# Gate projection of an encoder layer: B11 loaded earlier, stores of x1 transposed ahead of loads, VectorE's order at four places

## The chip, the cores and the metric

The kernel runs on one core of a Trainium2 chip. The metric is the device time of one execution in microseconds, the median of several runs. TensorE (PE in the rows) multiplies matrices, VectorE (DVE) and ScalarE (ACT) work on tiles in on-chip memory, GpSimd (POOL) takes a few subtractions, and SyncE (SP) issues every DMA. Each engine runs its own list of instructions in order; semaphores order the engines among each other.

## The reference

One post-norm encoder layer over 1024 tokens of width 1024, all in float32:

```
mix = neighborhood_attention(x, w_qkv, rpb, w_o)
x   = layer_norm(ALPHA * x + mix)                       # x1
hid = square(relu(x @ w_ff1))                           # 1024 -> 4096
ple = sigmoid(x @ w_gate) * (p @ w_proj)                # w_gate 1024 x 1024
out = layer_norm(ALPHA * x + hid @ w_ff2 + ple)
```

To keep float32 accuracy every operand is split into a high and a low part, and a product is three matmuls per block of 128: high by high, low by high, high by low.

## The kernel before, in words

The program has three stretches. `attention` computes attention pair by pair and ends with the output projection: eight tiles of 128 tokens ("projection tiles", t = 0 to 7). For each tile VectorE forms x1 by a layer norm, TensorE transposes it (`turn_x1`), ScalarE copies the transposed tile into `S.whole[q]`, q = 0 and 1 (`x1_high`), and SyncE stores both halves to the DRAM tensor `S.x1T` (`store_whole`, two DMAs of 256 KB in rows of 512 bytes). `S.whole` has one buffer for each q, so the copies of tile t wait until the stores of tile t - 1 have landed (semaphore `x1T_stored`, 32 for each tile).

`mlp` then does the gate projection and the two MLP matrices. Each is a product of 2 x 2 blocks in Strassen's manner, with seven block products instead of eight. For the gate these run in the order of `GATE_PRODUCTS` = 1, 2, 5, 3, 6, 7, 4, each over four token tiles of 12 matmuls, so 48 matmuls a product. The blocks of x1 transposed are the quarters B11, B12, B22 and B21, read back from `S.x1T` (B12 in two pieces: three tiles, and the last one), and the blocks of `w_gate` are `g11`, `g12`, `g21`, `g22`. Products 1 and 2 use x1 as it lies on the chip. Product 5 needs, for its tile t, the combination B12 - B11 (for t = 3: the last piece of B12, which is awaited together with B22): `x_sum(0, t)` on VectorE, `x_high(0, t)` on ScalarE, `x_low(0, t)` on VectorE. Its weights are `gs1 = g21 + g22` (`w_gate_sum(0)`), split by `gate_operand_high(2)` and `gate_operand_low(2)`. Product 3 uses `g12` after `w_gate_sum(1)` and `w_gate_sum(2)`, which need `g11` and `g12`; its low part is `gate_operand_low(3, g12)`. After product 5 VectorE takes its banks out (`gate_part(0, t)`), after products 6, 7 and 4 the sums (`gate_total(0, t)`, `(1, t)`, `(2, t)`). Product 4 adds into the same four banks, so its tile t waits for `gate_total(1, t)`, and that waits for the first eight stores of the sigmoid's results.

All orders are written by hand: the sequence of calls in each engine's list is the order on that engine. SyncE's list at the seam, from projection tile 7 on, is: store of x1 of tile 6, `store_whole(5)`; then (in `mlp`, behind a wait for VectorE's last read of the projection banks) load `g21`, load B11, load `g22`, `store_whole(6)`, a wait for `x1T_stored` of seven tiles, three tiles of B12, the store of x1 of tile 7, loads of `g11` and `g12`, `store_whole(7)`, a wait for `x1T_stored` of eight tiles, the rest of B12, and B22.

The first MLP matrix has 16 units of seven products in the order `UNIT_STEPS` = 1, 4, 5, 6, 2, 7, 3, where product 4 belongs to the unit before. In the last unit product 4 comes by itself behind product 3; it adds into the bank of product 7, so it waits until VectorE has taken that bank out (`plus(stage[:, A22, :], ...)`, L2454, recorded as L2383). The second matrix follows; its first product needs `w2_low(0)` (2048 elements a partition) and, tile by tile, `hid_low(0, t)`; `ahead(u + 1, 4)` is `hid_low(0, 3)` in the last unit.

## Time and profile before

| | |
|---|---|
| median of 3 runs | 1236.14 us (1236.06 to 1236.35) |
| profiled execution | 1236.08 us |
| its span, first to last instruction | 1234.3 us |
| mean granted TensorE clock | 0.997 of full speed |
| busy: TensorE / VectorE / ScalarE / GpSimd | 99% / 71% / 48% / 10% |
| gate projection, first matmul of product 5 to first matmul of the MLP | 557.09 to 616.30 us |
| first matmul of the second MLP matrix | 921.82 us |

A row of a timeline is a run of like instructions: start, length, engine, line, operation, output and inputs, count, and in brackets how long the engine stood idle before it and what released it. Several instructions of VectorE or of TensorE overlap by a little, so a run of n is shorter than n single lengths. A matmul of 128x512 is listed with 0.39 us, and the next one starts 0.227 us after it. The line is that of a helper where one records many operations. Rows of before have line numbers of the kernel before; the changed kernel's are 2 to 9 higher.

### The profile page before, as it was taken

The page shows a single profiled execution, that of the slowest core. Times are in us where ns is not written, and L with a number is a line of the kernel's source. Part 1 is how long each engine was busy: PE and PEld are TensorE (multiplying, and loading weights), DVE is VectorE, ACT ScalarE, POOL GpSimd, SP SyncE. Part 2 cuts the span into 40 slices and gives each one's busy share as a digit, 9 for nine tenths or more (in the row PEclk, how much of TensorE's full clock was granted, in tenths as well). Part 3 has the DMA queues.
Part 4 walks back from the last instruction along what each step waited for, and adds up shares of the span by engine and source line. Part 5 has one row for each costly group of instructions (what it writes and reads, how often), then busy time and mean ns, then how long its engine had stood idle before and what let it go on. Part 6 is the DMA issues. An engine that isn't in the chain of part 4 may idle for free.

```text
span 1234.3 us, 17903 instructions
## 1 busy us (share of the span) xinstructions
PE 1217.4 (99%) x5820; PEld 1020.6 (83%) x5820; DVE 877.7 (71%) x1732; ACT 593.5 (48%) x1145; POOL 128.1 (10%) x81
## 2 busy tenths in 40 slices
PE   9999999999999999999999999999999999999997
PEld 7888888888888788887788888888888888888886
DVE  3677677777777857748877776777754675588786
ACT  3565655655556933234444444444453433333671
POOL 0212222222123623200000000000000000000000
PEclk9999999999999999999999999999999999999999
DMA  8332223223233757565466565665669776768533
GB/s 218 78 75 73 57 72 88 54 57 84 52 96 100 268 158 221 170 236 191 162 230 208 187 241 181 216 215 182 235 230 361 279 272 246 241 238 307 200 105 102
DMA packets 162694, 215.61 MB, mean 175 GB/s; under 512 B 11456, under 2 KB 91200, under 8 KB 162240
## 3 DMA queue, kind: packets, MB, share of 16 engines
q1 hardware_dynamic: 162624, 214.72, 53.7%
q8 instruction: 39, 0.64, 0.2%
q14 instruction: 31, 0.25, 0.1%
HBM read 147.57 MB, written 58.90 MB: 167 GB/s over the span
## 4 chain that ended last, share of the span: by engine, by line
PE 88%; DVE 5%; issue 3%; DMA 2%; ACT 1%; SPq 1%; DVEq 0%; ACTq 0%
PE bank L2717 25%; PE bank L2685 24%; PE bank L1170 18%; PE bank L1317 7%; PE bank L1271 3%; PE bank L1250 3%; PE bank L1229 3%; PE bank L1205 2%; DMA x_transposed<-x_T_whole 2%; PE bank L2641 1%; PE bank L1184 1%; DVE x_T_B L2201 1%; DVE gate_operand L2176 1%; PE bank L1221 1%; DVE x_combination L2171 1%
## 5 line engine op out<-in xcount | busy, mean ns | idle before, releaser
L860 ACT ACTIVATE probabilities<-negated_scores,negated_max 128x384 f32<-128x384 f32 (+1 forms) x128 | 75.6, 591 | 136.2 <-DVE negated_max L1063 135.7
L1170 PE MATMUL bank<-act_T_hi,w_qkv_hi 128*128 128x512 f32 x336 | 133.7, 398 | 0.0
L1170 PE MATMUL bank<-act_T_lo,w_qkv_hi 128*128 128x512 f32 x336 | 133.6, 398 | 0.0
L1170 PE MATMUL bank<-act_T_hi,w_qkv_lo 128*128 128x512 f32 x336 | 131.9, 393 | 0.0
L2685 PE MATMUL bank<-x_combination,weight_parts 128*128 128x512 f32 x504 | 118.5, 389 | 0.0
L1044 DVE TENSOR_TENSOR prob_T_lo<-bank,prob_T_hi 128x256 fp32r<-128x256 f32 (+2 forms) x160 | 69.0, 448 | 60.1 <-ACT prob_T_hi L851 58.5
L2685 PEld LDWEIGHTS bank<-x_combination,weight_parts 128*128 128x128 f32 x504 | 94.6, 188 | 19.6
L740 POOL TENSOR_TENSOR w_qkv_lo<-weight_raw,w_qkv_hi 128x1024 fp32r<-128x1024 f32 x21 | 50.3, 2393 | 282.8 <-ACT w_qkv_hi L806 282.8
L2685 PE MATMUL bank<-act_T_hi,weight_parts 128*128 128x512 f32 x240 | 77.2, 389 | 0.0
L1072 DVE TENSOR_SCALAR probabilities<-probabilities,total_reciprocal 128x384 f32<-128x384 f32 (+1 forms) x128 | 73.5, 574 | 4.6
L2046 ACT ACTIVATE hidden_staging<-hidden_staging 128x512 f32<-128x512 f32 x48 | 30.3, 632 | 96.0 <-DVE hidden_staging L2383 96.0
L2717 PE MATMUL bank<-x_combination,hidden_parts_odd 128*128 128x512 f32 (+1 forms) x324 | 73.1, 381 | 0.0
L2717 PE MATMUL bank<-w_ff_parts,weight_parts_early 128*128 128x512 f32 x312 | 73.0, 389 | 0.0
L2717 PE MATMUL bank<-w_ff_parts,weight_parts 128*128 128x512 f32 x312 | 73.0, 389 | 0.0
L2717 PE MATMUL bank<-x_combination,weight_parts 128*128 128x512 f32 x312 | 73.0, 389 | 0.0
L1170 PEld LDWEIGHTS bank<-act_T_hi,w_qkv_hi 128*128 128x128 f32 x336 | 63.2, 188 | 10.7
L1170 PEld LDWEIGHTS bank<-act_T_hi,w_qkv_lo 128*128 128x128 f32 x336 | 63.2, 188 | 10.8
L1170 PEld LDWEIGHTS bank<-act_T_lo,w_qkv_hi 128*128 128x128 f32 x336 | 63.2, 188 | 9.7
L2717 PEld LDWEIGHTS bank<-x_combination,hidden_parts_odd 128*128 128x128 f32 x324 | 59.3, 188 | 11.8
L2717 PEld LDWEIGHTS bank<-w_ff_parts,weight_parts 128*128 128x128 f32 x312 | 58.6, 188 | 12.2
L2717 PEld LDWEIGHTS bank<-x_combination,weight_parts 128*128 128x128 f32 x312 | 58.6, 188 | 12.2
L2717 PEld LDWEIGHTS bank<-w_ff_parts,weight_parts_early 128*128 128x128 f32 x312 | 58.6, 188 | 12.2
(262 smaller groups left out, 2820.9 us busy)
## 6 DMA issues: line engine op xcount, KB each, us to landing
hidden_combinations<-hidden_staging SPq DMA_DIRECT2D x112, 256.0 KB, 2.7
w_ff_in<-in_w_ff SPq DMA_DIRECT2D x27, 1024.0 KB, 7.7
weight_raw<-in_w_ff SPq DMA_DIRECT2D x25, 1024.0 KB, 5.5
weight_raw<-hidden_combinations SPq DMA_DIRECT2D x14, 1024.0 KB, 5.5
hidden_in<-hidden_combinations SPq DMA_DIRECT2D x14, 1024.0 KB, 5.6
weight_raw<-in_na_w_qkv SPq DMA_DIRECT2D x21, 512.0 KB, 4.4
bias_in<-rpb_rows SPq DMA_DIRECT2D x256, 6.0 KB
attention_T<-out_T SPq DMA_DIRECT2D x8, 512.0 KB, 3.1
```

What stands on the lines that cost most here:

```text
L740: nc.gpsimd.tensor_tensor(w[1][:, slot, :, :], S.raw[:, raw, :].rearrange("p (k n) -> p k n", k=KC), w[0][:, slot, :, :].bitcast(F32), ALU ...
L860: nc.scalar.activation(prob[:, u % 4, 0:n], score[:, u % 2, 0:n], ACT.Exp, scale=-1.0, bias=nmax[:, u % 4:u % 4 + 1], accum_out=total[:, u ...
L1044: last = nc.vector.tensor_tensor(pT_part(pT[1], g, first, count), tile_ps[u % 2][:, at * P:(at + count) * P].rearrange("p (b q) -> p b q", ...
L1072: nc.vector.tensor_scalar(prob[:, u % 4, 0:n], prob[:, u % 4, 0:n], recip[:, u % 4:u % 4 + 1], None, ALU.mult).then_inc(prob_ready, 1)
L1170: mm = nc.tensor.matmul(proj_ps[gi % 2][:, :], w[wp][:, (par + kind) % 2, k, :], S.act[ap][:, k, t * HALF:(t + 1) * HALF], start=(i == 0), ...
L1229: mm = nc.tensor.transpose(tile_ps[u % 2][:, i * P:(i + 1) * P], prob[:, u % 4, i * P:(i + 1) * P], S.ident[:, :])
L1250: mm = nc.tensor.matmul(score_ps[u % 2][:, 0:P * len(keys)], q_st[:, par, h, g * P:(g + 1) * P], k_st[part][:, par, h, cols], start=(part ...
L1271: mm = nc.tensor.matmul(out_ps[b][:, (mine[0] - 4 * b) * P:(mine[-1] + 1 - 4 * b) * P], v_cat[:, par, k, h, :, :].rearrange("p a d -> p (a ...
L1317: mm = nc.tensor.matmul(S.ps[2 * par + h][:, :], tile(ap, k), wo(wp, k)[:, h * HALF:(h + 1) * HALF], start=(k == 0 and n == 0), stop=(k == ...
L2046: nc.scalar.activation(stage[:, q, :], stage[:, q, :], ACT.Relu).then_inc(relu_done, 1)
L2685: mm = nc.tensor.matmul(bank, w1_part(wp, u, p)[:, k, :], x_part(ap, p, k), start=(k == 0 and n == 0 and p in (1, 5, 6)), stop=(k == KH4 - ...
L2717: mm = nc.tensor.matmul(bank, hid_part(ap, n, t)[:, k, :], weights(wp)[:, k, :], start=(start and k == 0 and i == 0), stop=(stop and k == ...
```

## The change

1. The tensor of B11 is allocated in `build_program` at the same place, and its load moves from `mlp` into projection tile 7 of `attention`, ahead of the store of x1 of tile 6. There it waits for GpSimd's split of the last attention tile (`o_lo`, whose raw tile lies in that place) and for `x1T_stored` of four tiles.
2. `store_whole(6)` moves from behind the load of `g22` to the end of projection tile 7, and `store_whole(7)` from behind the loads of `g11` and `g12` to ahead of them.
3. VectorE: `gate_operand_low(3, g12)` goes ahead of `x_low(0, 3)`; `gate_total(1, 0)` ahead of `sums_1_3(0)`; in the last unit of the first MLP matrix `w2_low(0)` and `hid_low(0, 3)` go behind the sum that empties product 7's bank.

```diff
@@ build_program
+        S.x11 = nc.alloc_sbuf_tensor_at("x1_T_B11", [P, KC // 2, HALF], F32, offset=S.free_at + 56 * KB)[:, :, :]
@@ attention, sync: tile(t, par, nth)
+                if t == GROUPS - 1:
+                    sp.wait_ge(o_lo, GROUPS + 2)
+                    sp.wait_ge(S.x1T_stored, 32 * (GROUPS // 2))
+                    sp.dma_start(S.x11, S.x1T[0, 0]).then_inc(S.wo_in[0], 16)
                 store(t - 1, 1 - par)
                 if t >= 2:
                     store_whole(sp, S, t - 2)
+                if t == GROUPS - 1:
+                    store_whole(sp, S, t - 1)
@@ mlp, sync
             load_block(g21, 0, 1, S.ff_in[0])
-            sp.wait_ge(S.x1T_stored, 32 * PAIR_TILES)
-            sp.dma_start(x11[:, :, :], S.x1T[0, 0]).then_inc(S.wo_in[0], 16)
             load_block(g22_first, 1, 1, S.ff_in[1])
-            store_whole(sp, S, GROUPS - 2)
             sp.wait_ge(S.x1T_stored, 32 * (GROUPS - 1))
             sp.dma_start(x12[:, :, 0:3 * P], S.x1T[0, 1][:, :, 0:3 * P]).then_inc(S.wo_in[1], 16)
             store_x1(sp, S, GROUPS - 1)
+            store_whole(sp, S, GROUPS - 1)
             load_block(g11, 0, 0, S.ff_in[2])
             load_block(g12, 1, 0, S.ff_in[3])
-            store_whole(sp, S, GROUPS - 1)
             sp.wait_ge(S.x1T_stored, 32 * GROUPS)
@@ mlp, vector: gate
             x_sum(0, 3)
+            gate_operand_low(3, g12)
             x_low(0, 3)
-            gate_operand_low(3, g12)
...
             gate_operand_low(6, g22)
+            gate_total(1, 0)
             sums_1_3(0)
-            gate_total(1, 0)
@@ mlp, vector: units of the first matrix
                     if u < LAST_UNIT:
                         sum_4(u + 1)
-                    else:
-                        w2_low(0)
-                    ahead(u + 1, 4)
+                        ahead(u + 1, 4)
                     dve.wait_ge(full[7], u + 1)
                     dve.wait_ge(evacuated, evacuations(u + 1, 5))
                     plus(stage[:, A22, :], bank_b(u), stage[:, A22, :], evacuated)
+                    if u == LAST_UNIT:
+                        w2_low(0)
+                        ahead(u + 1, 4)
                     ahead(u + 1, 5)
```

SyncE's list at the seam, before; `whole0` and `whole1` are the halves of `S.whole`, `weight_raw` takes `g21`, `act_f32_0` and `act_f32_1` take `g11` and `g12`:

```order
L1754 DMA weight_raw<-in_w_ple_gate 128x4x512 [waits embed_stored2,y_free,embed_stored1,embed_stored0]
L1833 DMA x1_T_B11_5469<-x1_transposed 128x2048 [waits x1_T_stored]
L1754 DMA w_gate_A22_5463<-in_w_ple_gate 128x4x512
L287 DMA x1_transposed<-x1_T_whole0_58 512x1x128 [waits x1_T_copied]
L287 DMA x1_transposed<-x1_T_whole1_59 512x1x128 [waits x1_T_copied]
L1837 DMA x1_T_B12_5466<-x1_transposed 128x4x384 [waits x1_T_stored]
L293 DMA x_after_attention<-x1_tile_49 128x1024 [waits x1_ready]
L1754 DMA act_f32_0_5461<-in_w_ple_gate 128x4x512
L1754 DMA act_f32_1_5462<-in_w_ple_gate 128x4x512
L287 DMA x1_transposed<-x1_T_whole0_58 512x1x128 [waits x1_T_copied]
L287 DMA x1_transposed<-x1_T_whole1_59 512x1x128 [waits x1_T_copied]
L1843 DMA x1_T_B12_5466<-x1_transposed 128x4x128 [waits x1_T_stored]
```

The same stretch of SyncE's list in the changed kernel:

```order
L289 DMA x1_transposed<-x1_T_whole0_59 512x1x128 [waits x1_T_copied]
L289 DMA x1_transposed<-x1_T_whole1_60 512x1x128 [waits x1_T_copied]
L1750 UNCONDITIONAL_BRANCH
L1763 DMA weight_raw<-in_w_ple_gate 128x4x512 [waits embed_stored2,y_free,embed_stored1,embed_stored0]
L1763 DMA w_gate_A22_5471<-in_w_ple_gate 128x4x512
L1843 DMA x1_T_B12_5474<-x1_transposed 128x4x384 [waits x1_T_stored]
L295 DMA x_after_attention<-x1_tile_49 128x1024 [waits x1_ready]
L289 DMA x1_transposed<-x1_T_whole0_59 512x1x128 [waits x1_T_copied]
L289 DMA x1_transposed<-x1_T_whole1_60 512x1x128 [waits x1_T_copied]
L1763 DMA act_f32_0_5469<-in_w_ple_gate 128x4x512
L1763 DMA act_f32_1_5470<-in_w_ple_gate 128x4x512
L1849 DMA x1_T_B12_5474<-x1_transposed 128x4x128 [waits x1_T_stored]
```

The stores of tile 6 (first two rows) left the `mlp` list for the one of `attention`, those of tile 7 passed two loads, and the load of B11 has gone further up, out of this stretch.

VectorE's list at the end of the gate, before; `gate_operand_0` is the low part of product 4's weights, the rows into `hidden_staging` from bank 0 and bank 1 are `gate_total(1, 0)` and `(1, 1)`, `weight_sum` and the row behind it are `sums_1_3(0)`:

```order
L2176 TENSOR_TENSOR gate_operand_0_5459<-weight_raw,gate_operand_0_5459 128x2048 [waits gate_w_hi_done]
L2208 TENSOR_TENSOR weight_sum_5441<-weight_raw 128x512 [waits w_ff1_in0]
L2201 TENSOR_TENSOR weight_raw<-weight_raw 128x4x128 [waits w_ff1_sums_done]
L2273 TENSOR_TENSOR hidden_staging_5439<-bank0,gate_products_1_5_5471 128x512 [waits gate_sum,sigmoid_stored,gate_full]
L2182 TENSOR_TENSOR act_T_lo<-weight_raw,act_T_hi 128x4x128 [waits w_ff1_hi_done]
L2273 TENSOR_TENSOR hidden_staging_5439<-bank1,gate_products_1_5_5471 128x512 [waits gate_sum,sigmoid_stored,gate_full]
```

The same place in the changed kernel:

```order
L2182 TENSOR_TENSOR gate_operand_0_5467<-weight_raw,gate_operand_0_5467 128x2048 [waits gate_w_hi_done]
L2279 TENSOR_TENSOR hidden_staging_5447<-bank0,gate_products_1_5_5478 128x512 [waits gate_sum,sigmoid_stored,gate_full]
L2214 TENSOR_TENSOR weight_sum_5449<-weight_raw 128x512 [waits w_ff1_in0]
L2207 TENSOR_TENSOR weight_raw<-weight_raw 128x4x128 [waits w_ff1_sums_done]
L2188 TENSOR_TENSOR act_T_lo<-weight_raw,act_T_hi 128x4x128 [waits w_ff1_hi_done]
L2279 TENSOR_TENSOR hidden_staging_5447<-bank1,gate_products_1_5_5478 128x512 [waits gate_sum,sigmoid_stored,gate_full]
```

The sum of bank 0 passed two instructions; nothing else moved there.

VectorE's list in the last unit of the first matrix, before; `w_ff2_parts` is `w2_low(0)`, the row under it `hid_low(0, 3)`, the row of bank 3 the sum that empties product 7's bank:

```order
L2197 TENSOR_TENSOR weight_parts_early_5437<-weight_raw,weight_parts_early_5437 128x512 [waits hidden_hi_done]
L2197 TENSOR_TENSOR weight_parts_5436<-weight_raw,weight_parts_5436 128x512 [waits hidden_hi_done]
L2187 TENSOR_TENSOR w_ff2_parts_5438<-weight_raw,w_ff2_parts_5438 128x2048 [waits w_ff2_hi_done]
L2197 TENSOR_TENSOR weight_parts_5436<-weight_raw,weight_parts_5436 128x512 [waits hidden_hi_done]
L2383 TENSOR_TENSOR hidden_staging_5439<-bank3,hidden_staging_5439 128x512 [waits ff1_product_evacuated,ff1_product7_full]
L2383 TENSOR_TENSOR hidden_staging_5439<-bank5,hidden_staging_5439 128x512 [waits ff1_product_evacuated,ff1_product3_full]
```

The same place in the changed kernel:

```order
L2203 TENSOR_TENSOR weight_parts_early_5445<-weight_raw,weight_parts_early_5445 128x512 [waits hidden_hi_done]
L2203 TENSOR_TENSOR weight_parts_5444<-weight_raw,weight_parts_5444 128x512 [waits hidden_hi_done]
L2389 TENSOR_TENSOR hidden_staging_5447<-bank3,hidden_staging_5447 128x512 [waits ff1_product_evacuated,ff1_product7_full]
L2193 TENSOR_TENSOR w_ff2_parts_5446<-weight_raw,w_ff2_parts_5446 128x2048 [waits w_ff2_hi_done]
L2203 TENSOR_TENSOR weight_parts_5444<-weight_raw,weight_parts_5444 128x512 [waits hidden_hi_done]
L2389 TENSOR_TENSOR hidden_staging_5447<-bank5,hidden_staging_5447 128x512 [waits ff1_product_evacuated,ff1_product3_full]
```

The sum of bank 3 passed both subtractions.

## Rows read from the trace of the kernel before

**Rows 1.** Waits of TensorE from 540 to 720 us: engine, line, releaser, total, times, longest.

```profile
PE bank L2641 <- DVE x_combination L2171: 3.0, 2, 1.9
```

**Rows 2.** Timeline of TensorE, gate products (L2641) up to the MLP (L2685).

```profile
554.75 0.39 PE L2641 MATMUL bank<-gate_w_lo,act_T_hi 128*128 128x512 f32 x1
557.09 10.06 PE L2641 MATMUL bank<-gate_operand,x_combination 128*128 128x512 f32 x36 [1.95 <-DVE x_combination L2171]
568.22 3.00 PE L2641 MATMUL bank<-gate_operand,x_combination 128*128 128x512 f32 x12 [1.07 <-DVE x_combination L2171]
...
581.99 21.92 PE L2641 MATMUL bank<-gate_operand,x_combination 128*128 128x512 f32 x96
605.29 11.17 PE L2641 MATMUL bank<-gate_operand,x_combination 128*128 128x512 f32 x48 [1.38 <-DVE hidden_staging L2273]
616.30 0.39 PE L2685 MATMUL bank<-act_T_hi 128*128 128x512 f32 x1
```

**Rows 3.** Windows: busy time of each engine, then granted TensorE clock, DMA share, GB/s.

```profile
534.00:546.00 12.00, 12.00 (x59) 10.02 (x58) 4.77 (x10) 1.40 (x3) 0.00 (x0) 1.00 0.88 307
...
557.00:561.00 4.00, 3.91 (x10) 3.13 (x11) 3.90 (x4) 0.49 (x2) 0.00 (x0) 0.57 0.62 196
```

**Rows 4.** Timeline of SyncE's DMA issues at the seam.

```profile
516.59 1.38 SPq L287 DMA_DIRECT2D x_transposed<-x_T_whole  x2
...
533.30 0.39 SPq L1754 DMA_DIRECT2D weight_raw<-in_w_ple_gate  x1
...
534.76 3.12 SPq L287 DMA_DIRECT2D x_transposed<-x_T_whole  x2
```

**Rows 5.** Chain that ended last, in order of time: start, length, what.

```profile
535.73 10.51 DMA x_transposed<-x_T_whole
...
550.45 9.61 DMA x_transposed<-x_T_whole
...
560.69 5.21 DMA x_T_B<-x_transposed
```

**Rows 6.** Timeline of ScalarE: copies of x1 transposed, high part of product 3's weights.

```profile
529.84 0.61 ACT L269 ACTIVATE x_T_whole<-bank 128x512 f32<-128x512 f32 x1
...
546.32 0.60 ACT L269 ACTIVATE x_T_whole<-bank 128x512 f32<-128x512 f32 x1 [7.75 <-DMA x_transposed<-x_T_whole]
...
562.66 1.92 ACT L1920 ACTIVATE gate_operand<-act_f 128x2048 fp32r<-128x2048 f32 x1 [5.17 <-DVE act_f L2201]
```

**Rows 7.** Timeline of VectorE in the gate projection.

```profile
565.99 0.69 DVE L2201 TENSOR_TENSOR x_T_B<-x_T_B,x_T_B 128x512 f32<-128x512 f32 x1 [3.36 <-DMA x_T_B<-x_transposed]
...
570.19 1.28 DVE L2264 TENSOR_TENSOR gate_products<-bank,gate_product 128x512 f32<-128x512 f32 x2
...
601.01 2.29 DVE L2176 TENSOR_TENSOR gate_operand<-weight_raw,gate_operand 128x2048 fp32r<-128x2048 f32 x1 [2.50 <-ACT gate_operand L1920]
...
604.55 0.68 DVE L2273 TENSOR_TENSOR hidden_staging<-bank,gate_products 128x512 f32<-128x512 f32 x1
```

**Rows 8.** Timeline of GpSimd: the split of the last attention tile.

```profile
509.22 2.41 POOL L793 TENSOR_TENSOR attention_tile_lo<-attention_tile,attention_tile_hi 128x1024 fp32r<-128x1024 f32 x1 [9.37 <-ACT attention_tile_hi L964]
```

**Rows 9.** Timeline of TensorE, last unit of the first MLP matrix.

```profile
915.27 0.39 PE L2685 MATMUL bank<-x_combination,act_T_lo 128*128 128x512 f32 x1
...
917.99 0.39 PE L2685 MATMUL bank<-act_T_hi,act_T_lo 128*128 128x512 f32 x1
918.96 0.73 PE L2685 MATMUL bank<-x_combination,act_T_hi 128*128 128x512 f32 x2 [0.58 <-DVE hidden_staging L2383]
...
921.82 1.52 PE L2717 MATMUL bank<-w_ff_parts,weight_parts_early 128*128 128x512 f32 x6
```

**Rows 10.** Timeline of VectorE, last unit of the first MLP matrix.

```profile
915.41 2.29 DVE L2187 TENSOR_TENSOR w_ff_parts<-weight_raw,w_ff_parts 128x2048 fp32r<-128x2048 f32 x1 [3.26 <-ACT w_ff_parts L1969]
...
918.22 1.28 DVE L2383 TENSOR_TENSOR hidden_staging<-bank,hidden_staging 128x512 f32<-128x512 f32 x2
```

More of the change, by code:

```diff
@@ L1523, in mlp @@
         gs2 = at("w_gate_S2", [P, KH4, HALF], free + 48 * KB)[:, :, :]
-        x12, x22, x21, x11 = (at(f"x1_T_{n}", [P, KH4, HALF], free + place * KB)
-                              for n, place in (("B12", 32), ("B22", 40), ("B21", 48), ("B11", 56)))
+        x12, x22, x21 = (at(f"x1_T_{n}", [P, KH4, HALF], free + place * KB)
+                         for n, place in (("B12", 32), ("B22", 40), ("B21", 48)))
+        x11 = S.x11
         x_raw = [x11, x11, x22, x11]
```

## The prediction

> **What bounds the kernel now.** TensorE is busy for 99% of the span, so only its gaps and its slow stretches can be won. I read its waits first, then its timeline. In the 180 us around the gate projection the waits view has two lines: two waits for product 5's combinations [rows 1], and one for a sum in front of product 4. The timeline places them: 1.95 us before product 5, 1.07 us before its fourth tile, 1.38 us before product 4 [rows 2]. A view of the granted clock adds what the waits don't show: from 557 to 561 us, right behind the first wait, the mean is 0.57 [rows 3], mostly the lower of the two levels, 1.2 GHz. A fourth wait of 0.58 us stands at the end of the first MLP matrix [rows 9].
>
> Behind the first two waits stands a queue of DMAs. `S.whole` has one buffer for each half, so ScalarE's copies of tile 7 wait for the stores of tile 6. These were ready to go at 530.4 us (the second copy ends there) but SyncE issues them from 534.76 us on, behind three loads of 1 MB [rows 4, 6]; the second lands 10.51 us after its issue [rows 5], and the copies start at 546.32 us, after 7.75 us of waiting [rows 6]. The stores of tile 7 repeat it: behind `g11` and `g12` they take 9.61 us, and only then may B22 be loaded, 5.21 us more [rows 5]. VectorE waits 3.36 us for it [rows 7].
>
> **What the gaps cost.** A matmul follows the last one after (21.92 - 0.39) / 95 = 0.2266 us [rows 2].
> - Product 5 could start at 554.75 + 0.23 = 554.98 us and starts at 557.09: 2.11 us.
> - Its first 36 matmuls would take 8.16 us; they occupy 557.09 to 567.15 - 0.39 + 0.23 = 566.99 us: 1.74 us lost at the low clock.
> - Tile 3 starts at 568.22 instead of 566.99: 1.23 us.
> - Product 4 could start at 581.99 + 96 x 0.2266 = 603.74 us and starts at 605.29: 1.55 us.
> - The 12 matmuls behind the second wait take 3.00 us where 11 x 0.2266 + 0.39 = 2.88 would do, the 48 of product 4 are 616.30 - 605.29 = 11.01 where 10.88 would do: 0.25 us.
> Together 6.9 us: 240 matmuls in 54.4 us would put the MLP at 609.4 instead of 616.30 us.
> - In the last unit product 4 could start at 917.99 + 0.23 = 918.22 and starts at 918.96; then 12 matmuls take 2.86 instead of 2.72 [rows 9]: 0.88 us.
> All of it is 7.8 us; I take 7.7, since a tenth may be the plain pace of product 3.
>
> **The change part by part.** *Stores of tile 6 early.* The copies end at 530.4 us [rows 6] and the queue is then free: SyncE issues nothing more before `g21` at 533.30 us [rows 4]. An uncrowded pair should land 3 to 4 us after the copies, an estimate from the crowded 10.51 us as upper end and the 1.38 us of two issues as lower; I take 534, since nothing is ahead. The three-quarter load of B12 can then follow `g22` at once, at about 534.7 instead of 546 us, and the copies of tile 7 need not wait for a store: they run once TensorE has turned the tile, by 540 us, 6 us before now.
>
> *B11 early.* The wait for GpSimd's split is over at 509.22 + 2.41 = 511.63 us [rows 8], and SyncE is free at 516.59 + 1.38 = 517.97 us [rows 4], so the added wait holds up nothing. The load meets only the stores of tile 4 in the queue. At 307 GB/s [rows 3] 1 MB takes 3.4 us, so it is gone before the next store. If it did push the stores of tile 5 and the copies behind them by all of its 3.4 us, the stores of tile 6 would go out at 533.8 instead of 534.76 us, still earlier than now: its cost lies between 0 and that, off the path, and I take 0. It also takes 1 MB out of the crowd between 533 and 560 us.
>
> *Stores of tile 7 early, `g11` and `g12` late.* This is where the change pays something. What must land from 533.3 us on, in order of issue: `g21`, `g22`, 768 KB of B12, 512 KB of x1, 512 KB of stores, `g11`, `g12` (6.03 MB up to here), then 256 KB of B12 and 1 MB of B22 (7.34 MB in all). The window from 534 to 546 us moved 307 GB/s [rows 3]; the slower reckoning is 3.67 MB from the issue at 533.30 to the landing at 535.73 + 10.51 us, 284 GB/s [rows 4, 5]. So `g12` lands at 553.6 to 554.5 us and B22 at 557.9 to 559.1 us, instead of 565.9. The stores themselves are in the middle of this, so the wait for them no longer drains the queue.
>
> What must be ready when, if TensorE runs through: product 5 at 555.0 us. `gs1` and three tiles of B12 are there by about 544 us; VectorE then needs one sum of 2.3 us, three of 0.6, a low part of 2.3 and three of 0.6, ScalarE 1.9 and two of 0.6 between them (sizes of these forms in [rows 6, 7]), some 10 us at most, so 554 us at worst and 551 where the two engines overlap. Both the wait and, with it, the low clock go.
>
> Tile 3 of product 5 at 555.0 + 36 x 0.2266 = 563.1 us. Now VectorE has `gate_operand_low(3)` ahead of `x_low(0, 3)`. From B22: 0.7 (sum) + 2.3 + 0.7 = 3.6 us [rows 7], so 561.5 to 562.7 us. From `g12`: 2.3 + 1.9 (ScalarE) [rows 6] + 2.3 + 0.7 = 7.2, so 560.8 to 561.7 us. It fits, by 0.4 to 1.6 us. The swap itself costs up to 1.6 us on this path (2.3 in place of the 0.7 for which VectorE would wait for ScalarE) and gives product 3 its weights sooner, which has until 565.9 us either way. By itself I count it 0.
>
> Product 4 at 555.0 + 192 x 0.2266 = 598.5 us. VectorE is the limit there: from the first `gate_part` at 570.19 to the end of `gate_operand_low(6)` at 601.01 + 2.29 = 603.30 us are 33.1 us, 2.5 of them waiting [rows 7]. Started at 561.5 to 562.7 it ends at 594.6 to 595.8, and `gate_total(1, 0)` 0.7 us later: 2 to 3 us before need. So `gate_total` ahead of `sums_1_3` (two sums, 1.3 us in [rows 7]: 604.55 - 603.30) is no longer what decides; it is spare. Without the earlier queue it alone would win 1.3 us.
>
> *Last unit.* Product 7 ends at 915.27 + 0.39 = 915.66 us [rows 9]; the sum that empties its bank takes 0.7 us [rows 10], so TensorE has it by 916.4, before 918.22. The 2.29 us of `w2_low(0)` [rows 10] then end at 918.7; the second matrix needs them at 921.82 - 0.88 = 920.94 us. `hid_low(0, 3)` follows, for a tile 8 us later. SyncE's load behind it moves by 1 us and is not needed for another 20.
>
> *A page on the clock.* The row shows the clock low only after the longest of these gaps, 1.95 us; after 1.38 and 1.07 us the pace stays near 0.227 us [rows 2, 3]. The Trainium skill, "TensorE: Matmul & The Clock Gate", section "Why this matters for your kernels", warns of idle gaps longer than this one. By that rule the low stretch would not be this gap's doing and its 1.74 us would stay.
>
> **The rivals.** (a) *The clock falls anyway* near 557 us, for something other than the gap: 1228.4 + 1.7 = 1230.1. Against it: no other stretch read here is low. The page just named would be for it.
> (b) *B22 lands late.* Beyond 559.5 us every microsecond is one of waiting at tile 3, and a wait of 2 us brings the low clock again, 1.7 us. At 562 us (263 GB/s) that is 2.5 + 1.7: 1232.6; in between, 1229 to 1232. For it: 512-byte rows now stand ahead of the loads, and the margin is 0.4 to 1.6 us. Against: the queue never drains now.
> (c) *Slower.* VectorE's swap at tile 3, with B22 no earlier than before. If it lands at 565.9 us, `x_low(0, 3)` ends at 569.5 instead of 568.1, TensorE waits 6.4 us, then runs at the low clock: 3.1 us worse than before at that place, against 1.6 won at product 4 and 0.9 in the last unit: 1236.7. It decides from a landing at 565.3 us; slower by over 0.2% needs 567.7 us, 1238.6.
> (d) *The last unit gives its part back*, the first product of the second matrix waiting for `w2_low(0)`: only if that ends over 2.2 us later than reckoned. 1229.3.
> (e) *The gain is swallowed later*, by a transfer in the MLP that doesn't move with the engines: about 1235. Against it: the waits view has TensorE waiting for no DMA after the gate.
>
> **How the numbers follow.** The profiled execution took 1236.08 us, 0.06 below the median. 1236.1 - 7.7 = **1228.4 us**, with its own range of 1228.0 to 1229.2. Chances: forecast 0.62, (a) 0.07, (b) 0.15, (c) 0.07 (0.04 of it beyond 0.2%), (d) 0.05, (e) 0.04. There is nothing below the forecast but the 0.1 us left out and the scatter of the runs, 0.3 us; upward the range reaches through (a), (d) and most of (b), to 1231.8; some 0.14 is left out. 0.2% (2.5 us) is about what a measurement of this kernel can tell from no change. Faster by more than that: 0.62 + 0.07 + 0.15 + 0.05 = 0.89; within: 0.03 + 0.04 = 0.07; slower: 0.04.
>
> **What would show it.** Right: the copies of tile 7 before 541 us; product 5 starting within 0.3 us of product 2's end with the clock at full; the 240 matmuls of products 5 to 4 in 54 to 55 us; B22 landing by 559 us; no wait of TensorE for L2389 near 910 us. Wrong: the copies of tile 7 still waiting for a store (then the stores of tile 6 are not what blocks them); a wait at product 5's tile 3 (b, c); a wait at product 4 with VectorE busy throughout; half clock without a gap (a).

## The result, and the profile of the changed kernel

The changed kernel took 1228.01 us, median of 4 executions (1227.43 to 1228.23), beside 1236.24 for the kernel before on the same chip: ratio 0.993, 95% interval [0.9913, 0.9947]. The forecast was 1228.4. On the 1236.14 us given ahead of the prediction the ratio makes 1227.5, and that lies below the low end of the range, 1228.0. The ratio is one of means (1227.92 and 1236.56), and one of the four executions of before took 1237.70; the medians alone have a ratio of 0.9933, which makes 1227.9. By the interval, 1225.4 to 1229.6, the forecast can't be told from either. Direction and mechanism came out; the gain was put a little too small, by less than the scatter. The profiled execution took 1228.21 us, 7.87 less than that of before; the prediction's sum was 7.8, of which it took 7.7.

The head of the profile's page, span and busy time:

```profile
span 1226.4 us, 17904 instructions
PE 1213.7 (99%) x5820; PEld 1018.7 (83%) x5820; DVE 879.2 (72%) x1732; ACT 593.7 (48%) x1145; POOL 127.4 (10%) x81
```

TensorE's waits of the whole span, longest first; the columns are those of [rows 1]:

```profile
PE bank L1199 <- DVE negated_scores L1093: 1.7, 1, 1.7
PE bank L1237 <- DVE prob_T_lo L1052: 0.8, 2, 0.4
```

These are lines of the attention stage. The lines of [rows 1], the one for product 4 and the one of the last unit are gone. The chain of work that ended last says the same, in order of time (start, length, what); from 538.70 us on it stays on TensorE to the end of the second matrix:

```profile
538.70 70.76 PE bank L2648 x312
609.46 304.64 PE bank L2692 x1344
914.10 304.80 PE bank L2724 x1356
```

In [rows 5] the same stretch held three DMAs of 10.51, 9.61 and 5.21 us. TensorE's timeline, which answers [rows 2] and [rows 9]; the first row is product 5, the second products 6, 7 and 4, then the first matmul of the MLP and those of the second matrix:

```profile
554.90 11.04 PE L2648 MATMUL bank<-gate_operand,x_combination 128*128 128x512 f32 x48
576.66 32.80 PE L2648 MATMUL bank<-gate_operand,x_combination 128*128 128x512 f32 x144
609.30 0.39 PE L2692 MATMUL bank<-act_T_hi 128*128 128x512 f32 x1
913.94 5.60 PE L2724 MATMUL bank<-w_ff_parts,weight_parts_early 128*128 128x512 f32 x24
```

No row has a bracket. 240 matmuls take 609.30 - 554.90 = 54.40 us, the 54.4 of the prediction; the MLP starts 616.30 - 609.30 = 7.00 us earlier, the second matrix 921.82 - 913.94 = 7.88 us earlier, so the last unit gives 0.88. The windows that answer [rows 3] (busy times, clock, DMA share, GB/s):

```profile
534.00:546.00 12.00, 12.00 (x58) 10.00 (x57) 8.96 (x14) 5.25 (x9) 0.00 (x0) 1.00 1.01 339
546.00:556.00 10.00, 10.00 (x45) 8.28 (x45) 9.23 (x7) 5.70 (x9) 0.00 (x0) 1.00 1.05 393
557.00:561.00 4.00, 4.00 (x19) 3.32 (x18) 3.66 (x5) 1.36 (x3) 0.00 (x0) 1.00 0.70 267
```

The clock is at full from 557 to 561 us, and the queue moves 339 GB/s from 534 to 546 us, where it moved 307, and 393 from 546 to 556 us, where the same window of before has 277. SyncE's issues show how it came about; B11, the stores of tiles 5 and 6 (four in one row), three tiles of B12, the stores of tile 7, `g11` and `g12`, B22:

```profile
518.00 0.74 SPq L726 DMA_DIRECT2D x_T_B<-x_transposed  x1
...
524.68 6.22 SPq L289 DMA_DIRECT2D x_transposed<-x_T_whole  x4
...
534.17 0.58 SPq L1843 DMA_DIRECT2D x_T_B<-x_transposed  x1
...
538.97 1.50 SPq L289 DMA_DIRECT2D x_transposed<-x_T_whole  x2
540.51 1.80 SPq L1763 DMA_DIRECT2D act_f<-in_w_ple_gate  x2
...
547.86 0.62 SPq L1850 DMA_DIRECT2D x_T_B<-x_transposed  x1
```

B12's load waits for the stores of tile 6 and is issued by 534.75 us, so they had landed. On ScalarE the first copy of tile 7 answers the row with 7.75 us of waiting in [rows 6]; on VectorE the row of B22, `gate_operand_low(3)`, `x_low(0, 3)` and, further down, the sum of bank 0 for product 4 answer [rows 7]:

```profile
538.35 0.59 ACT L271 ACTIVATE x_T_whole<-bank 128x512 f32<-128x512 f32 x1
```

```profile
556.36 0.69 DVE L2207 TENSOR_TENSOR x_T_B<-x_T_B,x_T_B 128x512 f32<-128x512 f32 x1 [0.95 <-DMA x_T_B<-x_transposed]
557.39 2.29 DVE L2182 TENSOR_TENSOR gate_operand<-act_f,gate_operand 128x2048 fp32r<-128x2048 f32 x1 [0.34 <-ACT gate_operand L1926]
559.60 0.69 DVE L2177 TENSOR_TENSOR x_combination<-x_T_B,x_combination 128x512 fp32r<-128x512 f32 x1
...
593.90 0.68 DVE L2279 TENSOR_TENSOR hidden_staging<-bank,gate_products 128x512 f32<-128x512 f32 x1
...
908.70 0.69 DVE L2389 TENSOR_TENSOR hidden_staging<-bank,hidden_staging 128x512 f32<-128x512 f32 x1 [3.55 <-PE bank L2692]
909.31 2.28 DVE L2193 TENSOR_TENSOR w_ff_parts<-weight_raw,w_ff_parts 128x2048 fp32r<-128x2048 f32 x1
```

Tile 3's combination is ready at 560.29 us, TensorE wants it at 554.90 + 36 x 0.2266 = 563.06. The sum for product 4 ends at 594.58, wanted at 576.66 + 96 x 0.2266 = 598.41. The last two rows, of the last unit, answer [rows 10].

### The profile page after: what moved, and what is told of

It is laid out like the page before. It is cut to its first block, busy times and chain, and to the rows that moved or that the text cites. A ratio compares the mean times of both kernels' runs of the same rounds, so it can differ in the third digit from the quotient of the medians.

```text
span 1226.4 us, 17904 instructions
## 1 busy us (share of the span) xinstructions
PE 1213.7 (99%) x5820; PEld 1018.7 (83%) x5820; DVE 879.2 (72%) x1732; ACT 593.7 (48%) x1145; POOL 127.4 (10%) x81
## 4 chain that ended last, share of the span: by engine, by line
PE 94%; DVE 2%; issue 2%; ACT 1%; DMA 1%; SPq 0%; DVEq 0%; ACTq 0%
PE bank L2724 25%; PE bank L2692 25%; PE bank L1178 18%; PE bank L1325 7%; PE bank L2648 6%; PE bank L1279 3%; PE bank L1258 3%; PE bank L1237 3%; PE bank L1213 2%; PE bank L257 1%; PE bank L1229 1%; DMA weight_raw<-in_na_w_qkv 1%; PE bank L1192 1%; DVE probabilities L1080 1%; DVE prob_T_lo L1052 1%
```

## The experiments

Fourteen runs were made, in four groups; within a group they share the chip and the executions of before (medians 1236.24, 1235.72, 1235.84 and 1235.80). Where nothing else is said, an edit is made on the changed kernel.

| run | edit | median, us | executions, us | ratio, interval |
|---|---|---|---|---|
| e1 | the changed kernel again | 1227.9 | 1227.7 to 1228.4 | 0.9934 [0.992, 0.9948] |
| e2 | two gate orders of VectorE undone | 1227.82 | 1227.6 to 1228.0 | 0.9932 [0.9917, 0.9947] |
| e3 | last unit undone | 1229.04 | 1228.3 to 1229.4 | 0.994 [0.9925, 0.9955] |
| e4 | before, with VectorE's orders only | 1236.72 | 1234.3 to 1237.8 | 1.0001 [0.9992, 1.001] |
| e5 | B11 undone | 1227.87 | 1227.5 to 1228.6 | 0.9935 [0.9919, 0.9952] |
| e6 | stores of tile 6 undone | 1231.14 | 1229.2 to 1234.3 | 0.9965 [0.9954, 0.9977] |
| e7 | stores of tile 7 undone | 1227.89 | 1227.6 to 1228.2 | 0.9937 [0.9921, 0.9954] |
| e8 | a wait put before product 5 | 1229.79 | 1229.5 to 1232.1 | 0.9957 [0.9943, 0.9971] |
| e9 | e2, e5 and e7 together | 1230.29 | 1229.0 to 1230.5 | 0.9954 [0.994, 0.9967] |
| e10 | a wait put before product 4 | 1231.68 | 1230.0 to 1232.9 | 0.9965 [0.9953, 0.9977] |
| e11, e12 | before, profiled again | 1236.25, 1235.24 | one each | |
| e13 | e9, `gate_total(1, 0)` ahead again | 1228.73 | 1228.3 to 1229.1 | 0.9942 [0.9925, 0.9959] |
| e14 | e9, stores of tile 7 ahead again | 1227.79 | 1227.6 to 1228.9 | 0.9936 [0.9919, 0.9953] |

### Again, and each part undone

> The changed kernel once more, in pairs with the kernel before. If the gain is only the four waits of TensorE and the low clock behind the first (7.9 us between the two profiled executions), the ratio is 0.9936 and the median difference 7.7 to 8.1 us. Rival: there is something more, which the profiled execution does not hold, since two earlier runs lay 0.4 and 0.8 us below it: then the difference is 8.3 to 8.8 us.

It repeats, 8.3 us below the median of before. That is above the theory's 7.7 to 8.1 and at the low edge of the rival's range; the runs below that don't wait in the gate lie 7.8 to 8.4 us under before (e2, e5, e7, e14), so the runs don't settle whether there is more than the waits and the clock.

```diff
+            x_low(0, 3)
             gate_operand_low(3, g12)
-            x_low(0, 3)
...
-            gate_total(1, 0)
             sums_1_3(0)
+            gate_total(1, 0)
```

> The changed kernel with VectorE's two swaps in the gate undone (gate_operand_low(3) behind x_low(0, 3), gate_total(1, 0) behind sums_1_3(0)). Theory: with the queue's new order both are spare. VectorE ends gate_operand_low(6) at 594 us, the two sums take 1.3 us, gate_total(1, 0) would end at 596 us, and TensorE comes to product 4 at 598.4: no wait, 0.0 us against the changed kernel. Rival: gate_total ahead of the sums is what removed the wait before product 4: then 1.4 us come back, 1229.5.

No time is lost, and TensorE waits nowhere in the gate: beside the earlier queue both orders are spare. They are not alike, though. The sum of bank 0 ends 2.5 us before TensorE wants it here (595.75 against 598.25), 3.8 us in the changed kernel, so `gate_total` ahead adds 1.3 us of margin. At tile 3 it is the other way: B22's sum starts at 556.39 us, as in the changed kernel (556.36), but the combination is ready at 558.47 instead of 560.29 us. The swap takes 1.7 us of margin there: 4.4 us without it, 2.8 with it.

```profile
557.78 0.69 DVE L2177 TENSOR_TENSOR x_combination<-x_T_B,x_combination 128x512 fp32r<-128x512 f32 x1 [0.70 <-ACT x_combination L1943]
```

```diff
                         sum_4(u + 1)
-                        ahead(u + 1, 4)
+                    else:
+                        w2_low(0)
+                    ahead(u + 1, 4)
...
-                    if u == LAST_UNIT:
-                        w2_low(0)
-                        ahead(u + 1, 4)
```

> The changed kernel with w2_low(0) and hid_low(0, 3) put back ahead of the sum that empties product 7's bank in the last unit. Theory: the 0.58 us wait of TensorE returns there with a slow start, 0.9 us in all, and nowhere else: 1228.9 beside 1228.0. Rival: the second matrix gains the same time back because w2_low(0) is earlier: 0.0 us.

1.1 us above e1. TensorE's wait in the last unit is back, by its timeline:

```profile
912.35 0.73 PE L2691 MATMUL bank<-x_combination,act_T_hi 128*128 128x512 f32 x2 [0.58 <-DVE hidden_staging L2389]
```

The part keeps its gain to the end of the kernel.

For e5, B11's load goes back behind `g21`:

```diff
-                    sp.dma_start(S.x11, S.x1T[0, 0]).then_inc(S.wo_in[0], 16)
...
             load_block(g21, 0, 1, S.ff_in[0])
+            sp.dma_start(x11[:, :, :], S.x1T[0, 0]).then_inc(S.wo_in[0], 16)
```

> The changed kernel with the load of B11 back between g21 and g22. Theory: 1 MB more in the crowd moves everything behind it by about 3 us: the four rows that wait on DMAs (g22 541.0, three tiles of B12 544.7, B22 556.4 us in the changed kernel) come 3 us later; product 5's first combination is then ready at 552.5 (needed at 554.9), that of tile 3 at 563.2 (needed at 563.1): no wait or one of some tenths, 0.0 to 0.5 us against the changed kernel's 1228.0. Rival, B11 out of the crowd is what removes the first wait: it returns with its low clock, 1230 to 1232.

The same time, but with the margin at tile 3 used up: VectorE, by its timeline, now waits for `g22`, ends `x_low(0, 3)` at 562.57 + 0.69 = 563.26 us, and TensorE, which starts product 5 at 555.29, wants it at 563.45.

```profile
545.34 2.29 DVE L2246 TENSOR_TENSOR w_gate_S<-weight_raw,w_gate_A 128x2048 f32<-128x2048 f32 x1 [4.29 <-DMA w_gate_A<-in_w_ple_gate]
...
562.57 0.69 DVE L2175 TENSOR_TENSOR x_combination<-x_T_B,x_combination 128x512 fp32r<-128x512 f32 x1
```

For e6 and e7 the two stores go back, each alone:

```diff
-                if t == GROUPS - 1:
-                    store_whole(sp, S, t - 1)
...
             load_block(g22_first, 1, 1, S.ff_in[1])
+            store_whole(sp, S, GROUPS - 2)
```

> The changed kernel with the stores of tile 6 back behind the loads of g21 and g22. Theory, by their place in the queue: they land at about 542 to 543 us instead of 534, the copies of tile 7 wait for them until then, the three tiles of B12 land at about 548 instead of 544.7 us, the first combination of product 5 is ready at about 553 us, 2 us before need, B22 at 557.5 us: 0.0 us against 1228.0, though ScalarE's wait for the stores returns. Rival, these stores alone are what held product 5: its wait and low clock return, 1230 to 1232.

```diff
-            store_whole(sp, S, GROUPS - 1)
             load_block(g11, 0, 0, S.ff_in[2])
             load_block(g12, 1, 0, S.ff_in[3])
+            store_whole(sp, S, GROUPS - 1)
```

> The changed kernel with the stores of tile 7 back behind the loads of g11 and g12. Theory: product 5 starts on time, the stores land at about 553 us with the queue run dry, B22 5.2 us after that at 559 us, tile 3's combination at 562.6 us against a need at 563.1: no wait or some tenths, 0.0 to 0.7 us against 1228.0. Rival: B22 as late as in the kernel before (566 us): tile 3 waits 6 us and more, 1235.

Undoing the stores of tile 7 costs nothing: B22's sum comes at 558.60 us, 2.2 us later than with the change, and no wait of TensorE follows. Undoing those of tile 6 costs 3.2 us against e1 in the median, the only part of the gate that can't be spared by itself. In its profiled execution (1229.78 us) product 5 starts on time, but tile 3 waits; TensorE's row, and VectorE's for B22:

```profile
564.56 2.97 PE L2647 MATMUL bank<-gate_operand,x_combination 128*128 128x512 f32 x12 [1.63 <-DVE x_combination L2176]
```

```profile
560.57 0.69 DVE L2206 TENSOR_TENSOR x_T_B<-x_T_B,x_T_B 128x512 f32<-128x512 f32 x1 [1.03 <-DMA x_T_B<-x_transposed]
```

B22 is 4.2 us later than with the change, more than the 2.8 us of margin there. VectorE's swap has a part in it: `x_low(0, 3)` ends 3.85 us after the start of B22's sum (564.42 us), in e2 after 2.08 us. By that estimate the old order would have had it ready at 562.65 us, and TensorE wanted it at 562.77; no run undid both. The theory's 0.0 us is missed. The rival's time came out in the median, but not its mechanism in the trace, where product 5 has no wait. Other executions of e6 reach 1234.33; what they waited for no trace shows.

### Which parts are needed together

Undone singly, three parts cost nothing; that doesn't say they can go together.

> Kernel before with two things of the change alone: the stores of tile 6 at the end of projection tile 7, and the last unit's order; B11, the stores of tile 7 and the two gate orders of VectorE as before. Each of these three, undone alone, cost nothing against the changed kernel (1227.8 to 1227.9). Theory 'each is spare by itself, the stores of tile 6 carry the gate's gain': 1227.9 to 1228.3, no wait of TensorE in the gate projection. Rival 'they share one margin, spare one at a time and not together': the stores of tile 7 again drain the queue behind g11 and g12, and 1 MB of B11 stands in the crowd once more. 8.3 MB from 533.3 us at 290 GB/s and 2 us of draining put B22 at 562 to 564 us, tile 3 of product 5 waits 0.4 to 2.4 us, VectorE comes to product 4 0.5 to 2 us late: 1229 to 1232.

They can't: 2.4 us are lost in the median, 1.6 in the profiled execution (1229.50). The rival's time came out. B22 was less late than it reckoned: its sum starts at 560.32 us, and TensorE's timeline has 0.20 us at tile 3, with the old order of VectorE there (e6, with the new one, has 1.63 at nearly the same B22). At product 4 it has 1.41 us, and there the sum of bank 0 stands behind two sums on VectorE:

```profile
562.55 2.99 PE L2646 MATMUL bank<-gate_operand,x_combination 128*128 128x512 f32 x12 [0.20 <-DVE x_combination L2175]
...
599.62 11.18 PE L2646 MATMUL bank<-gate_operand,x_combination 128*128 128x512 f32 x48 [1.41 <-DVE hidden_staging L2277]
```

```profile
597.55 0.69 DVE L2212 TENSOR_TENSOR weight_sum<-weight_raw 128x512 f32<-128x512 f32 x1
598.27 0.69 DVE L2205 TENSOR_TENSOR weight_raw<-weight_raw 128x512 f32<-128x512 f32 x1
598.88 0.68 DVE L2277 TENSOR_TENSOR hidden_staging<-bank,gate_products 128x512 f32<-128x512 f32 x1
```

Two more runs put back one part each.

```diff
+            gate_total(1, 0)
             sums_1_3(0)
-            gate_total(1, 0)
```

> As the kernel with the stores of tile 6 and the last unit alone (1230.3), and gate_total(1, 0) ahead of sums_1_3(0). There TensorE waited 1.41 us at product 4 and 0.20 us at tile 3; the sum of bank 0 began at 598.88, behind two sums of 1.33 us, and TensorE was through at 576.29 + 96 x 0.2266 = 598.04 us. Theory 'the order of the sum is what is left at product 4': the sum begins at 597.55, TensorE starts 1.33 us earlier, waits 0.1: 1229.0. Rival 'the wait there is B22's lateness and no order helps': VectorE's whole row is late, 1230.3 again.

```diff
+            store_whole(sp, S, GROUPS - 1)
             load_block(g11, 0, 0, S.ff_in[2])
             load_block(g12, 1, 0, S.ff_in[3])
-            store_whole(sp, S, GROUPS - 1)
```

> As the kernel with the stores of tile 6 and the last unit alone (1230.3), and the stores of tile 7 ahead of g11 and g12. Theory 'the queue alone is enough, VectorE's orders at the gate are not needed': B22's sum comes at about 558.8 instead of 560.3 us, tile 3 does not wait, and the old order puts the sum of bank 0 at 598.88 - 1.5 = 597.4, before TensorE needs it: 1227.9 to 1228.2. Rival 'the four parts share one margin and three of them are needed': TensorE still waits 1 us or more at product 4, 1229 or above.

Both theories held; they don't exclude each other. In e13 the sum of bank 0 comes 1.26 us earlier and the wait at product 4 is gone, 0.3 us stay at tile 3. In e14 B22's sum comes 2.6 us earlier than in e9, VectorE's whole row with it, and no wait is listed at all. The rows are VectorE's sum of bank 0 in e13 and B22's sum in e14:

```profile
597.62 0.68 DVE L2277 TENSOR_TENSOR hidden_staging<-bank,gate_products 128x512 f32<-128x512 f32 x1
```

```profile
557.71 0.69 DVE L2205 TENSOR_TENSOR x_T_B<-x_T_B,x_T_B 128x512 f32<-128x512 f32 x1 [0.42 <-DMA x_T_B<-x_transposed]
```

So the stores of tiles 6 and 7 and the last unit alone give the whole gain, with nothing to spare at product 4 in e14: the sum of bank 0 ends at 597.65 us and TensorE wants it at 575.91 + 96 x 0.2266 = 597.66. B11 early and `gate_total` ahead add margin; the swap at tile 3 takes some (e2). None of these kernels is faster than the changed one by more than the scatter.

VectorE's orders without the queue: part 3 of the change, put into the kernel before, with SyncE's list left as it was.

```diff
+            gate_operand_low(3, g12)
             x_low(0, 3)
-            gate_operand_low(3, g12)
...
+            gate_total(1, 0)
             sums_1_3(0)
-            gate_total(1, 0)
...
                     plus(stage[:, A22, :], bank_b(u), stage[:, A22, :], evacuated)
+                    if u == LAST_UNIT:
+                        w2_low(0)
+                        ahead(u + 1, 4)
```

> The kernel before with VectorE's four moves only, the queue as it was. Theory: the first wait and its low clock stay. At tile 3 of product 5 gate_operand_low(3) now stands in front of x_low(0, 3), which ends at 569.5 instead of 568.1 us; the gap there grows from 1.07 to about 2.5 us, which by the theory that a gap of 2 us brings the low clock costs another 1.7 us; the wait before product 4 goes (1.5 us) and that in the last unit (0.9 us): 1236.1 + 1.4 + 1.7 - 1.5 - 0.9 = 1236.8. Rival, the low clock is no gap's doing: 1235.1. Rival, VectorE's order is what the gain comes from: under 1233.

The mean is that of before, but the executions fall into two groups, four from 1234.3 to 1235.3 and six from 1236.5 to 1237.8. The profiled one is the fastest, 1234.29. There the waits at product 4 and in the last unit are gone, and the swap at tile 3 costs what it should: the combination comes after `gate_operand_low(3)`, at 568.22, 1.4 us later than the old order would have put it (565.41 + 2 x 0.7 = 566.8), and TensorE waits 2.35 us. TensorE's rows, VectorE's row, and the windows behind the two waits:

```profile
556.65 10.05 PE L2642 MATMUL bank<-gate_operand,x_combination 128*128 128x512 f32 x36 [1.88 <-DVE x_combination L2171]
569.05 2.96 PE L2642 MATMUL bank<-gate_operand,x_combination 128*128 128x512 f32 x12 [2.35 <-DVE x_combination L2171]
```

```profile
568.22 0.68 DVE L2171 TENSOR_TENSOR x_combination<-x_T_B,x_combination 128x512 fp32r<-128x512 f32 x1
```

```profile
557.00:561.00 4.00, 4.00 (x13) 3.08 (x12) 3.90 (x3) 0.06 (x1) 0.00 (x0) 0.60 0.51 158
569.00:573.00 4.00, 3.95 (x18) 3.31 (x19) 4.00 (x7) 1.69 (x3) 0.00 (x0) 1.00 0.59 225
```

The clock falls behind the first wait and not behind the second. So the theory's 1236.8 is near the median, 1236.72, but the trace doesn't show the second low stretch that its sum holds. The executions from 1237.3 us up have a mean granted clock of 0.995 or 0.996, the others 0.997 or 0.998; that would fit a second low stretch, but no trace of such an execution was taken, so it stays open.

### What a gap of TensorE costs

Two runs put one wait into the changed kernel, which has no others there.

```diff
                 if n >= 2 and t == 0:
                     pe.wait_ge(S.gate_lo, n + 3)
+                if p == 5 and t == 0:
+                    pe.wait_ge(xc_raw, PAIR_TILES)
```

> The changed kernel, with TensorE made to wait before product 5 for the sum x_sum(0, 3), which VectorE ends at 557.05 us: a gap of about 1.9 us at the place where the kernel before had one of 1.95 us, and nothing else late. If the gap brings the low clock, TensorE runs at half clock for 3 to 4 us behind it and 36 matmuls take 10 us: 2.1 + 1.7, 1231.8; if it does so in some executions only, the times spread over 1230 to 1232. Rival, the low clock in the kernel before had another cause: full clock, 1230.1.

```diff
+                if p == 4 and t == 0:
+                    pe.wait_ge(g_sum, gate_summed(3, PAIR_TILES - 1))
```

> Changed kernel, TensorE made to wait at product 4 for the sum of the fourth bank (gate_total(1, 3)) in place of the first: a gap where the trace shows none, about 2 us, since three more sums of 0.68 us follow the first, which now ends 3.8 us before it is needed, with w1_low and sums between them. Theory 'a gap costs its length, and half clock behind it only in some executions': gap of g us read in the trace, median 1227.9 + g, single executions up to 1.9 us above the others. Rival 'a gap of about 2 us always brings the low clock': 1227.9 + g + 1.7 in every execution. If g comes out under 0.5 us the run tells nothing on the clock and shows how much is spare at product 4.

The gap of e8 is 1.66 us, and in three of five executions the time is 1.6 to 1.9 us above e1: the gap alone. Two are longer, 1230.67 and 1232.1. In the profiled one (1229.53) the clock stays at full behind the gap:

```profile
556.15 11.13 PE L2650 MATMUL bank<-gate_operand,x_combination 128*128 128x512 f32 x48 [1.66 <-DVE x_T_B L2207]
```

```profile
557.00:561.00 4.00, 4.00 (x20) 3.30 (x19) 3.31 (x3) 0.79 (x2) 0.00 (x0) 1.00 0.54 205
```

The gap of e10 is 2.06 us; five of six executions are 3.5 to 5.0 us above e1, and the profiled one (1232.40) shows why: 48 matmuls take 613.52 - 600.91 = 12.61 us instead of 10.88, 1.73 more, part of them at half clock. TensorE's row and the windows behind it:

```profile
600.91 12.77 PE L2650 MATMUL bank<-gate_operand,x_combination 128*128 128x512 f32 x48 [2.06 <-DVE hidden_staging L2279]
```

```profile
600.00:604.00 4.00, 3.08 (x8) 2.47 (x9) 2.68 (x6) 2.19 (x4) 0.00 (x0) 0.67 0.70 238
604.00:608.00 4.00, 4.00 (x17) 3.24 (x16) 1.37 (x3) 0.63 (x1) 0.00 (x0) 0.90 0.51 170
```

One execution of e10 took 1230.01, the gap alone; its mean granted clock is 0.998, that of the other five 0.997. So "always" falls, by the time of one execution that has no trace, and "only in some" understates it: by their times, the low clock was the rule behind 2.06 us. In e8 the longest execution, 1232.1, has a mean clock of 0.997 and the other four 0.998 or 0.999, which would fit a low stretch in that one alone; neither it nor the one of 1230.67 us was traced, so what made them longer stays open.

### The kernel before, profiled twice more

> Kernel before, profiled once more. Theory 'half clock follows the 2 us gap in some executions only': an execution of 1235 us has the same three waits and a granted clock of 1.00 from 557 to 561 us; one of 1236 or more has a clock below 0.8 there. Rival 'the clock always falls there, and the scatter of before comes from the lengths of the waits': clock near 0.57 in every execution, the waits' sum differing by as much as the time.

> As the run before it: a third profiled execution of the kernel before. Theory: low clock from 557 to 561 us only if the time is near 1236 or above. Rival: low clock at 557 to 561 us whatever the time.

TensorE's rows of product 5, and the window from 557 to 561 us; first the execution of 1236.25 us:

```profile
557.23 10.07 PE L2641 MATMUL bank<-gate_operand,x_combination 128*128 128x512 f32 x36 [2.24 <-DVE x_combination L2171]
568.41 2.98 PE L2641 MATMUL bank<-gate_operand,x_combination 128*128 128x512 f32 x12 [1.11 <-DVE x_combination L2171]
```

```profile
557.00:561.00 4.00, 3.77 (x11) 3.02 (x12) 3.90 (x4) 0.63 (x2) 0.00 (x0) 0.68 0.69 223
```

Then the one of 1235.24 us:

```profile
555.94 8.43 PE L2641 MATMUL bank<-gate_operand,x_combination 128*128 128x512 f32 x36 [1.73 <-DVE x_combination L2171]
567.35 2.97 PE L2641 MATMUL bank<-gate_operand,x_combination 128*128 128x512 f32 x12 [2.99 <-DVE x_combination L2171]
```

```profile
557.00:561.00 4.00, 4.00 (x19) 3.32 (x18) 3.90 (x2) 0.00 (x0) 0.00 (x0) 1.00 0.51 151
```

The rival, that the clock always falls, is out. The theory's link of time and clock came true, but not for the reason that it gives. Without the low clock TensorE is through with its 36 matmuls 1.6 us sooner and waits 1.9 us longer at tile 3, because that tile waits for B22 whatever the clock does. From the moment product 5 could start to the start of the MLP it is 61.67 us in the first of the two (616.49 - 554.82), 61.43 in the second (615.48 - 554.05) and 61.32 in the execution of the prediction (616.30 - 554.98). The 1 us between the two executions lies nearly all ahead of the gate projection: product 2 ends 0.77 us earlier.

## Why the prediction came out as it did

**The reading of the bound** held. Four waits and a stretch of low clock were the loss, all gone; from 500 us on the chain has no DMA left. The sum over the gate was 6.9 and measured 7.00, the last unit 0.88 and measured 0.88.

**The step that failed** is the rounding at the end of that sum and the low end built on it. "I take 7.7, since a tenth may be the plain pace of product 3" took away from a sum of 7.8 that came out as 7.88. "There is nothing below the forecast but the 0.1 us left out and the scatter of the runs, 0.3 us" took the scatter from three runs of before, all within 0.3 us. Those two make the low end, 1228.0. Beside the changed kernel a fourth execution of before took 1237.70 us, and it alone moves the ratio from what makes 1227.9 to what makes 1227.5. Over the groups above, executions of before lie between 1234.79 and 1238.21 us; the medians of the changed kernel and of the variants that don't wait in the gate lie 7.8 to 8.4 us below those of before (e2, e5, e7 and e14 among them). The low end ought to have carried that scatter, on both kernels: the terms were right to 0.1 us, the room below them was not. Between profiled executions of one kernel the difference arises ahead of the MLP: its second matrix takes 304.80 us in every one of them, its first 304.64 in every one that doesn't wait in the last unit. What the medians' 8.23 us hold beyond the 7.88 of the two traces stays open.

**The clock's 1.74 us** was right inside the sum, but in before it is no loss of its own. The sum ran from start to start, so it held whatever its pieces were; but "Both the wait and, with it, the low clock go" suggests a loss that could be won by itself. In the second execution above the clock was at full, and the time from product 5's due start to the MLP was the same to 0.24 us: the wait for B22 at tile 3 had taken its place. Where no later wait covers it, as in e10, the low clock costs 1.73 us, the predicted amount.

**Stores of tile 6:** forecast, B12's load at about 534.7 and the copies of tile 7 by 540 us; the load went out by 534.75, the copies ran from 538.35 to 539.93 without waiting for a DMA. By e6 this is the part that the gain can't do without while all others stand, VectorE's swap at tile 3 among them.

**B11:** forecast at nothing. It is issued at 518.00 us (517.97 reckoned) and TensorE waits nowhere for it. It buys no time (e5), but the landing of B22 comes 2.4 us earlier with it (556.36 against 558.77).

**The queue:** rates of 284 and 307 GB/s from before were too low for the new order: 339 and 393. In before the queue ran dry inside the stretch, with 30 GB/s from 545 to 547 us where the changed kernel has 389. `g12` was due at 553.6 to 554.5; the sums that read it ran from 550.73 us on without waiting for a DMA. B22 was due at 557.9 to 559.1, and its sum began at 556.36. The margin at tile 3 is therefore 2.8 us where 0.4 to 1.6 was reckoned, and at product 4 3.8 where 2 to 3 was.

**The rivals.** (a), the clock falling anyway, is refuted by the window from 557 to 561 us, at full clock in the changed kernel and in e1, e2, e5, e7 and e14. The Trainium skill, "TensorE: Matmul & The Clock Gate", section "Why this matters for your kernels", warns of idle gaps longer than the 1.95 us before product 5. The traces here have the clock low behind shorter ones already, of 1.88 to 2.24 us, and at full behind 2.35 and 2.99 us (e4, e12). (b), B22 late, didn't come true; e6 shows its wait, 1.63 us at tile 3 with B22 4.2 us later, but at full clock. (c), the swap that costs at tile 3 if B22 is no earlier, is what e4's trace shows: 1.4 us there, as (c) reckons it (569.5 against 568.1), but with the clock at full behind the wait; in the mean it stays level with before. (d) and (e) are out: in the changed kernel `w2_low(0)` ends at 911.59 us (911.7 by the forecast, moved by the 7.0 us of the gate), wanted at 913.94, and e3 shows that its part reaches the end of the kernel.

**Spare orders.** `gate_total` ahead of the sums was called spare beside the earlier queue: right (e2). "Without the earlier queue it alone would win 1.3 us": with the stores of tile 6 but not those of tile 7 it won 1.56 in the medians and 1.22 in the profiled executions (e13 against e9). The swap at tile 3, "By itself I count it 0", costs no time beside the earlier queue, but 1.7 us of margin (e2 against the changed kernel), near the 1.6 that the prediction names.

## What to carry to other kernels

When one engine is full, sum its losses from the moment it could start to the moment it does, stage by stage, and not by naming causes: a wait and a slow clock in front of the same late transfer replace each other. A store for which a buffer or a later load waits belongs ahead of bulk loads on its queue; here moving two such pairs of stores was enough for all of the gate's gain. Undo parts together as well as singly, since parts that share a margin all look free one at a time.

## What the runs showed of the hardware

The granted clock behind a gap of TensorE is not settled by the gap's length alone. In the profiled executions it fell to half, 1.2 GHz, right behind gaps of 1.88 (e4), 1.95 [rows 2, 3], 2.06 (e10) and 2.24 us (e11), and not behind 1.63 (e6), 1.66 (e8) and 1.73 (e12); but it stayed at full, 2.4 GHz, also behind 2.35 (e4) and 2.99 us (e12), both at tile 3 of product 5, some 8 to 10 us after another gap. The window from 569 to 573 us in e4, shown above, has a clock of 1.00, and so has that from 565 to 573 us in e12:

```profile
565.00:573.00 8.00, 5.65 (x25) 4.62 (x26) 7.18 (x10) 2.35 (x4) 0.00 (x0) 1.00 0.68 231
```

What makes the difference the runs don't show.
